# Loading the first acts and gates a pass earlier, and three slots per half in the products of 128 tokens

## The chip, the cores and the metric

The kernel runs on the 8 cores of one Trainium2 chip. There is one launch; the cores do not exchange data, each computes the output rows of its own tokens. The time is the device time in microseconds of the slowest core. Three runs of the kernel before gave 2152.83, 2153.77 and 2157.1 us. Another execution was profiled, 2136.75 us, and the trace is of that one. An engine is named by its short name or its long one: PE is TensorE, DVE VectorE, ACT ScalarE, POOL GpSimd, SP SyncE.

## The reference, cut to what matters

Two layers. Layer 0 mixes tokens by a short convolution, layer 1 by a dilated window attention. Each is followed by the same mixer over 16384 experts, and by a gated embedding.

```python
def peer_channel_mixer(h, w_q, sub_keys, u, v):
    q = (hf @ w_q)...reshape(n_tok, PEER_HEADS, 2, PEER_HALF)
    sub = jnp.einsum('thpc,hpkc->thpk', q, sub_keys)
    ...
    best_s, best_pos = lax.top_k(cand_s, PEER_TOPK)       # 16 experts for each of 8 heads
    gates = jax.nn.softmax(best_s, axis=-1)
    act = jnp.einsum('cd,ced->ce', xb, u[idx])
    a = g * jax.nn.gelu(act, approximate=False)
    return jnp.einsum('ce,ced->cd', a, v[idx])

# layer i
x = x + mixer(rms_norm(x, ...))
x = x + peer_channel_mixer(rms_norm(x, ffn_norm[i]), peer_w_q[i], peer_sub_keys[i], peer_u[i], peer_v[i])
x = x + jax.nn.sigmoid(rms_norm(x, ple_norm[i]) @ ple_w_gate[i]) * (p[i] @ ple_w_proj[i])
```

x has 512 rows of 1024 float32; peer_u and peer_v are 16384 x 1024 float32, 64 MB each and layer.

## The kernel before

**Tokens.** Layer 0 is computed on every core for the 320 tokens that its own output needs (`SEEN`, three tiles of 128, 64 columns of them padding), layer 1 for one tile of 128 (`OWN`, `span.by_rows`). Where the text says "128 tokens", it is `OWN`.

**Weights.** Each product streams its weights in chunks of 1 MB ([128, 2048] float32) into five buffers `raw`; SyncE issues these loads (`load_chunk`, L206), each once the chunk five before it is split. A float32 product is made of three: each chunk is split into a high part (`w_hi`, ScalarE, L226) and the rest (`w_lo`, VectorE, L237), and `three` (L255 to L257) multiplies hi by hi, hi by lo and lo by hi. So the path of a chunk is: load, `w_hi`, `w_lo`, products. The split halves lie in slots. `self.slots` gives how many: two, of which the first chunk of the next product already fills one while the last chunk is multiplied (`led`), or three with `w_hi_<tag>` and `w_lo_<tag>` besides. ScalarE splits chunk k when chunk k - slots is multiplied. `ahead` writes the order on ScalarE and VectorE: the split of chunk k + n ("lead") and then the other work that belongs to chunk k ("follow"), n being the slots less one.

**Experts.** All 16384 experts are multiplied, the gates being zero but for the chosen ones. `expert_acts` is the pass over peer_u (64 chunks, tag pu): products, gelu, and beside it the router on VectorE and ScalarE. From chunk H = 36 on it makes the gates of 8 tokens at a time, a "pair" of quads (one-hot rows on VectorE and ScalarE, 16 small products on TensorE, L1119, copies on ScalarE, L929); `pair_place` says beside which chunk each of the 40 pairs stands. In layer 0 the acts leave in 64 stores of two keys each through a ring of three, the gates in ten stores of 32 tokens each, both to HBM, on ScalarE's queue. `expert_sum` is the pass over peer_v (64 chunks, tag v): SyncE loads acts and gates back in 16 sets of 8 keys, the first set in two halves, VectorE multiplies them (`a_gate`, L1263), ScalarE and VectorE split the product (`a_hi` L1239, `a_lo` L1270), and TensorE multiplies by the chunk. Half a set serves two chunks. Between the two passes all engines meet at a barrier (the end of a `Block`). In layer 1 acts and gates stay in SBUF.

**The products of 128 tokens** are those of `product_rows` with `OWN`, 28 chunks in all: q (queries of the attention, 12 chunks, with the norm and rotation of the heads on VectorE beside it), o (4), pq (queries of the router, 8), and e of layer 1 (4, with the projection's own splits beside it). The passes of layer 1 over peer_u and peer_v have three slots already.

## Time and profile before

| | |
|---|---|
| median of three runs | 2153.77 us (2152.83 to 2157.1) |
| profiled execution | 2136.75 us, span 2135.0 us (core 7) |
| cores, span | 2124.0 to 2135.0 us |
| mean granted TensorE clock | 0.953 to 0.959 |
| TensorE, VectorE, ScalarE busy | 89%, 65%, 49% of the span |
| HBM | 200 GB/s over the span |
| pass over peer_u, layer 0 | about 275 to 800 us |
| pass over peer_v, layer 0 | about 801 to 1282 us |
| stages q, o, pq | 1460 to 1517, 1556 to 1572, 1580 to 1613 us |
| stage e of layer 1 | 2106 to 2126 us |
| start to start of a product of 320 columns | 0.147 us, 0.267 at the lower clock |
| start to start of a product of 512 columns (q, o, pq, e) | 0.234 us, 0.427 at the lower clock |

The page has the span in 40 equal slices of 53 us, each digit a busy share in tenths:

```
PE   5977999999999995999999997796767888989996
DVE  2263379898766653555455534546857889998885
ACT  4333353434777652333333323424546657767774
PEclk9998999999999997999999998898899989999998
```

The eight cores do the same work on other tokens. A row of a timeline names start and length in us, then engine, line, operation, output <- inputs, and in brackets how long the engine had been idle and what released it. Matmuls overlap, so their pace is read from start to start. The granted clock (PEclk) is a share of 2.4 GHz; 0.50 is the lower level, 1.2 GHz.

### The profile page before, as it was taken

The numbers are of one execution on the slowest core, as the hardware profiler recorded it, in microseconds if no ns is written. First come the engines' busy times: TensorE is split into PE (matmuls) and PEld (weight loads), VectorE is DVE, ScalarE is ACT, GpSimd is POOL, SyncE is SP. The second block draws the span as 40 slices with busy tenths as digits, with TensorE's granted clock in tenths as the row PEclk, the third lists the DMA queues.
The fourth block names the chain that finished last, engine by engine and source line by source line (L and its number), as shares of the span: only waits on it lengthen the run. The fifth ranks groups of instructions, "written<-read, shape, count | busy, mean of one in ns | idle before, by whom it ended". The sixth has DMA issues, their size and how long they took to land. (4 is left out here: it accounts for less than half of the span.)

```text
span 2135.0 us, 27916 instructions; the slowest of 8 cores (2124.0 to 2135.0 us)
## 1 busy us (share of the span) xinstructions
PE 1904.4 (89%) x11108; PEld 1739.3 (81%) x11108; DVE 1377.2 (65%) x2326; ACT 1040.8 (49%) x1249; POOL 58.3 (3%) x51
## 2 busy tenths in 40 slices
PE   5977999999999995999999997796767888989996
PEld 4976999999999995999999996575545667777774
DVE  2263379898766653555455534546857889998885
ACT  4333353434777652333333323424546657767774
POOL 0000000001000000000000000000200101000000
PEclk9998999999999997999999998898899989999998
DMA  6223346565566678777777723134166776669994
GB/s 198 99 98 103 136 144 217 195 202 172 190 224 215 235 248 254 233 243 236 238 241 239 261 99 106 70 119 150 67 208 228 276 245 235 226 217 344 340 345 144
DMA packets 108016, 429.20 MB, mean 201 GB/s; under 512 B 8816, under 2 KB 64112, under 8 KB 65392
## 3 DMA queue, kind: packets, MB, share of 16 engines
q1 hardware_dynamic: 89040, 385.48, 53.2%
q10 hardware_dynamic: 18848, 41.95, 5.5%
q8 instruction: 88, 1.44, 0.3%
q14 instruction: 40, 0.33, 0.1%
HBM read 384.94 MB, written 42.47 MB: 200 GB/s over the span
## 5 line engine op out<-in xcount | busy, mean ns | idle before, releaser
L237 DVE TENSOR_TENSOR w_lo<-raw,w_hi 128x2048 fp32r<-128x2048 f32 x236 | 574.6, 2437 | 423.2 <-ACT w_hi L226 386.2
L226 ACT ACTIVATE w_hi<-raw 128x2048 fp32r<-128x2048 f32 x236 | 452.0, 1915 | 354.1 <-PE y L257 195.7
L257 PE MATMUL acc_pu<-h_hi_p,w_lo 128*128 128x320 f32 x1024 | 316.3, 309 | 0.0
L255 PE MATMUL y<-a_hi,w_hi 128*128 128x320 f32 x688 | 215.1, 313 | 26.9 <-DVE a_lo L1270 19.0
L255 PE MATMUL acc_pu<-h_hi_p,w_hi 128*128 128x320 f32 x688 | 215.0, 313 | 1.6 <-PEq L591 1.6
L256 PE MATMUL y<-a_lo,w_hi 128*128 128x320 f32 x688 | 214.7, 312 | 0.0
L257 PE MATMUL y<-a_hi,w_lo 128*128 128x320 f32 x688 | 214.5, 312 | 0.0
L256 PE MATMUL acc_pu<-h_lo_p,w_hi 128*128 128x320 f32 x688 | 212.8, 309 | 0.0
L257 PEld LDWEIGHTS acc_pu<-h_hi_p,w_lo 128*128 128x128 f32 x1024 | 192.3, 188 | 0.0
L879 ACT ACTIVATE acts_ring<-acc_pu 128x320 f32<-128x320 f32 x128 | 56.2, 439 | 225.0 <-PE acc_pu L257 212.2
L255 PEld LDWEIGHTS y<-a_hi,w_hi 128*128 128x128 f32 x688 | 131.1, 191 | 27.4 <-issue 19.2
L237 DVE TENSOR_TENSOR w_lo_v<-raw,w_hi_v 128x2048 fp32r<-128x2048 f32 x42 | 96.3, 2292 | 76.4 <-ACT w_hi_v L226 76.0
L226 ACT ACTIVATE w_hi_v<-raw 128x2048 fp32r<-128x2048 f32 x42 | 80.5, 1917 | 107.3 <-PE y L257 92.1
L256 PEld LDWEIGHTS y<-a_lo,w_hi 128*128 128x128 f32 x688 | 131.1, 191 | 0.0
L257 PEld LDWEIGHTS y<-a_hi,w_lo 128*128 128x128 f32 x688 | 131.0, 190 | 0.0
L255 PEld LDWEIGHTS acc_pu<-h_hi_p,w_hi 128*128 128x128 f32 x688 | 129.3, 188 | 2.0 <-issue 1.7
L256 PEld LDWEIGHTS acc_pu<-h_lo_p,w_hi 128*128 128x128 f32 x688 | 129.3, 188 | 0.0
L1024 DVE TENSOR_SCALAR hot<-iota,picks_turned 128x128 f32<-128x128 f32 x448 | 120.3, 352 | 0.0
L1119 PE MATMUL quad<-hot 128*128 128x128 f32 x896 | 110.7, 276 | 7.9 <-issue 7.1
L1119 PEld LDWEIGHTS quad<-hot 128*128 128x128 f32 x896 | 106.9, 191 | 12.5 <-issue 10.2
L255 PE MATMUL acc_pu<-h_hi_p,w_hi_pu 128*128 128x320 f32 x336 | 105.1, 313 | 0.0
L257 PE MATMUL y<-a_hi,w_lo_v 128*128 128x320 f32 x336 | 103.9, 309 | 0.0
(352 smaller groups left out, 4045.1 us busy)
## 6 DMA issues: line engine op xcount, KB each, us to landing
raw<-in_peer_u SPq DMA_DIRECT2D x128, 1024.0 KB, 6.4
raw<-in_peer_v SPq DMA_DIRECT2D x128, 1024.0 KB, 10.8
expert_acts<-acts_ring ACTq DMA_DIRECT2D x64, 320.0 KB, 3.8
expert_gates<-sub ACTq DMA_DIRECT2D x10, 2048.0 KB, 9.1
a_raw<-expert_acts SPq DMA_DIRECT2D x15, 1280.0 KB, 8.5
a_gate<-expert_gates SPq DMA_DIRECT2D x15, 1280.0 KB, 15.7
raw<-in_peer_wq SPq DMA_DIRECT2D x16, 1024.0 KB, 7.3
raw<-in_a_w_in SPq DMA_DIRECT2D x12, 1024.0 KB, 6.2
```

The lines of the kernel that those rows point to most:

```text
L226: act.activation(self.hi(k), self.raw[:, c % RAW, :], ACT.Copy).then_inc(self.hi_ready, 1)
L237: eng.tensor_tensor(self.lo(k), self.raw[:, c % RAW, :], self.hi(k).bitcast(F32), ALU.subtract).then_inc(self.lo_of[c][0], 1)
L255: pe.matmul(out, lhi, rhi, start=first, stop=False)
L256: pe.matmul(out, lhi, rlo, start=False, stop=False)
L257: return pe.matmul(out, llo, rhi, start=False, stop=last)
L879: act.activation(ring[:, k % RING, b * W:(b + 1) * W], bank[n % 4][:, 0:W], ACT.Gelu).then_inc(out.sem, 1)
L1024: placed = dve.tensor_scalar(oh2[:, q % OHS, r, :], self.iota[:], turned[:, 1, t2:t2 + 1], turned[:, 2, t2:t2 + 1], ALU.is_equal, ALU.mult)
L1119: last = pe.matmul(token, oh1[:, q % OHS, r, :], oh2[:, q % OHS, r, :], start=True, stop=True)
```

## The change

It does four things.

1. In layer 0, at the end of the pass over peer_u, SyncE loads the acts of the first four keys and their gates (`first_loads`) into the part of `sub` that the even groups of gates have left; the last group of gates follows when its store is down. In the pass over peer_v the first half of set 0 is read from there. `a_raw` moves into the rest of `sub`, which is kept for that pass, and `yT` takes the place of `a_gate`, so its padding is set when the last product is done.
2. `room_for_pairs` is two chunks less in layer 0: the 40 pairs stand beside chunks 36 to 59 and no longer 36 to 61.
3. `product_rows` takes three slots for each half when the tile is one of 128 tokens; ScalarE and VectorE then split two chunks ahead. VectorE's split also waits for the product that last read its slot.
4. `slot` gives the three places in another order, so that the chunk that is led lands in one of the two kept ones.

```diff
--- before.py
+++ after.py
@@ -186,8 +186,12 @@
 
 
         slots, first = self.slots[part], self.first_slots[part]
-        step = -1 if slots == 3 and first == 1 else 1
-        return (first + step * k) % slots
+        if slots < 3:
+            return (first + k) % slots
+        places = [first, 1 - first, 2]
+        if self.total % 3 == 2:
+            places = [first, 2, 1 - first]
+        return places[k % 3]
 
     def hi(self, k):
         n = self.slot(0, k)
...
@@ -240,9 +244,9 @@
 
         pe.wait_ge(*self.lo_of[self.chunks + k])
 
-    def ahead(self, total, lead, follow):
-
-        n = self.slots[1] - 1
+    def ahead(self, total, lead, follow, n=None):
+
+        n = n or self.slots[1] - 1
         for k in range(n):
             lead(k)
         for k in range(total):
...
@@ -458,7 +462,7 @@
         out = self.counter("rows_out")
         n = span.n
         with ExitStack() as ctx:
-            self.begin(total, next_src is not None, ctx, tag)
+            self.begin(total, next_src is not None, ctx, tag, (3, 3) if span.by_rows else (2, 2))
             sets = 4 if span.by_rows else 2
             bank = self.banks(f"acc_{tag}", ctx, sets * n)
             with self.nc.Block() as block:
...
@@ -478,7 +482,7 @@
                             heads.root(act, k // 2 - 1)
                         if beside:
                             beside.scalar(act, k)
-                    self.ahead(total, lambda k: self.split_hi(act, (done, n), k), follow)
+                    self.ahead(total, lambda k: self.split_hi(act, (done, n), k), follow, self.slots[0] - 1)
                     if heads:
                         heads.root(act, total // 2 - 1)
 
...
@@ -499,7 +503,7 @@
                             heads.turn(dve, j - 1, bank[(j - 1) % sets * n:], out)
                         if beside:
                             beside.vector(dve, k)
-                    self.ahead(total, lambda k: self.split_lo(dve, k), evacuate)
+                    self.ahead(total, lambda k: self.split_lo(dve, k, (done, n)), evacuate, self.slots[1] - 1)
                     if heads:
                         j = total // 2 - 1
                         heads.turn(dve, j, bank[j % sets * n:], out)
...
@@ -542,7 +546,7 @@
         with ExitStack() as kept, ExitStack() as ctx:
             ring = None if span.by_rows else self.tensor(f"acts_ring{layer}", [P, RING, self.per_store(span) * span.width], ctx=kept)
             weighed = self.tensor(f"weighed{layer}", [P, NKEY, P], ctx=kept) if span.by_rows else None
-            sub = self.tensor(f"sub{layer}", [P, PH * 2 * NKEY if span.by_rows else 2 * NKEY * GT], ctx=ctx)
+            sub = self.tensor(f"sub{layer}", [P, PH * 2 * NKEY if span.by_rows else 2 * NKEY * GT], ctx=ctx if span.by_rows else kept)
             h_hi = self.tensor(f"h_hi_p{layer}", [P, DK, span.room], F32R, ctx)
             h_lo = self.tensor(f"h_lo_p{layer}", [P, DK, span.room], F32R, ctx)
             self.norm(f"p{layer}", 3 + layer, h_hi, h_lo, span)
...
@@ -755,7 +766,7 @@
         groups = units // GROUP
         parts = 4 * groups
         part_place = [n * H // parts for n in range(parts)]
-        room_for_pairs = total - (1 if span.by_rows else 2) - H
+        room_for_pairs = total - (1 if span.by_rows else 4) - H
         pair_place = [H + j * room_for_pairs // pairs for j in range(pairs)]
         slots = (3, 3) if span.by_rows else (3, 2)
         split_ahead, ahead = slots[0], slots[1] - 1
...
@@ -837,8 +848,17 @@
 
                     for r in range(0 if span.by_rows else RING):
                         sp.wait_ge(ring_sem[r].sem, ring_sem[r].base + 16 * (len(range(r, stores, RING)) - 1))
-                    for r in range(0 if span.by_rows else 2):
-                        sp.wait_ge(g_stored[r].sem, g_stored[r].base + 16 * len(range(r, W // GT, 2)))
+                    if not span.by_rows:
+
+                        first_acts, first_gates = self.first_loads(sub)
+                        last = W // GT - 1
+                        sp.wait_ge(g_stored[0].sem, g_stored[0].base + 16 * (last // 2 + 1))
+                        sp.wait_ge(g_stored[1].sem, g_stored[1].base + 16 * (last // 2))
+                        first_in = self.counter("a_first_in")
+                        sp.dma_start(first_acts, acts[0:4].rearrange("i p t -> p i t")).then_inc(first_in.sem, 16)
+                        sp.dma_start(first_gates[:, 0:last, :], gates[0:last, :, 0:4, :].rearrange("c p i t -> p c (i t)")).then_inc(first_in.sem, 16)
+                        sp.wait_ge(g_stored[1].sem, g_stored[1].base + 16 * (last // 2 + 1))
+                        sp.dma_start(first_gates[:, last:last + 1, :], gates[last:last + 1, :, 0:4, :].rearrange("c p i t -> p c (i t)")).then_inc(first_in.sem, 16)
 
                 @block.gpsimd
                 def _(pool):
...
@@ -1150,7 +1170,7 @@
                 s.base += n
             self.end()
 
-    def expert_sum(self, layer, span, v_src, next_src, weighed):
+    def expert_sum(self, layer, span, v_src, next_src, weighed, sub):
 
 
 
...
@@ -1186,7 +1208,9 @@
 
                 def whole(h):
                     g, j = divmod(h, 2)
-                    return weighed[:, h * PER:(h + 1) * PER, :] if span.by_rows else a_raw[:, g % slots, half_of(j), :]
+                    if span.by_rows:
+                        return weighed[:, h * PER:(h + 1) * PER, :]
+                    return first_acts if h == 0 else a_raw[:, g % slots, half_of(j), :]
 
                 with self.nc.Block() as block:
                     @block.sync
...
@@ -1207,8 +1231,6 @@
 
                                 for stored in ring_sem:
                                     sp.wait_ge(stored.sem, stored.base)
-                            if g == 0:
-                                load_part(g, half_of(0), first_in)
                             load_part(g, half_of(1) if g == 0 else slice(0, SET), a_in[r])
                         for g in range(0 if span.by_rows else slots):
                             load_a(g)
...
@@ -1255,11 +1278,12 @@
                                 return
                             g, j = divmod(h, 2)
                             if h == 0:
-                                dve.wait_ge(first_in.sem, first_in.base + 16 * loads)
+                                dve.wait_ge(first_in.sem, first_in.base + 48)
                             else:
                                 dve.wait_ge(a_in[g % slots].sem, a_in[g % slots].base + 16 * loads * (g // slots + 1))
-                            acted = a_raw[:, g % slots, half_of(j), :].rearrange("p i (c t) -> p i c t", t=GT)
-                            gated = gate[:, g % slots].rearrange("p c (i t) -> p i c t", t=GT)[:, half_of(j)]
+                            acted = whole(h).rearrange("p i (c t) -> p i c t", t=GT)
+                            gated = (first_gates.rearrange("p c (i t) -> p i c t", t=GT) if h == 0 else
+                                     gate[:, g % slots].rearrange("p c (i t) -> p i c t", t=GT)[:, half_of(j)])
                             dve.tensor_tensor(acted, acted, gated, ALU.mult).then_inc(a_n.sem, 1)
 
                         def a_split(h):
...
@@ -1308,7 +1332,7 @@
                                     last = self.three(pe, bank[d][:, 0:W], hi[:, w], lo[:, w],
                                                       a_hi[:, g % 2, j, :], a_lo[:, g % 2, j, :], k + b == 0, k * 2 + b == NKEY - 1)
                             last.then_inc(done.sem, 1)
-            for s, n in ((done, total), (first_in, 16 * loads), (a_n, 0 if span.by_rows else 2 * G), (a_hi_n, 2 * G), (a_lo_n, 2 * G), *((r, 16 * loads * G // slots) for r in a_in)):
+            for s, n in ((done, total), (first_in, 0 if span.by_rows else 48), (a_n, 0 if span.by_rows else 2 * G), (a_hi_n, 2 * G), (a_lo_n, 2 * G), *((r, 16 * loads * G // slots) for r in a_in)):
                 s.base += n
             if W < room:
                 padded.base += 1
```

**SyncE's queue between the passes of layer 0.** `lo_ready_dve` is the split that frees a `raw` buffer, `ring_stored` and `gates_stored` are the landed stores of acts and gates. Before:

```order
L206 DMA raw<-in_peer_u 128x2048 [waits lo_ready_dve] x59
L206 DMA raw<-in_peer_v 128x2048 [waits lo_ready_dve] x5
L832 UNCONDITIONAL_BRANCH [waits gates_stored0,ring_stored2,gates_stored1,ring_stored1,ring_stored0]
L1192 UNCONDITIONAL_BRANCH [waits barrier_Pool_Activation_PE_DVE_SP_release]
L1197 DMA a_raw<-expert_acts 128x4x320
L1198 DMA a_gate<-expert_gates 128x10x128
L1197 DMA a_raw<-expert_acts 128x4x320
L1198 DMA a_gate<-expert_gates 128x10x128
L1197 DMA a_raw<-expert_acts 128x8x320
L1198 DMA a_gate<-expert_gates 128x10x256
```

The change (`sub` is named here for the first loads and for what was `a_raw`):

```order
L210 DMA raw<-in_peer_u 128x2048 [waits lo_ready_dve] x59
L210 DMA raw<-in_peer_v 128x2048 [waits lo_ready_dve] x5
L858 DMA sub<-expert_acts 128x4x320 [waits gates_stored0,ring_stored2,gates_stored1,ring_stored1,ring_stored0]
L859 DMA sub<-expert_gates 128x9x128
L861 DMA sub<-expert_gates 128x128 [waits gates_stored1]
L843 UNCONDITIONAL_BRANCH
L1216 UNCONDITIONAL_BRANCH [waits barrier_Pool_Activation_PE_DVE_SP_release]
L1221 DMA sub<-expert_acts 128x4x320
L1222 DMA a_gate<-expert_gates 128x10x128
L1221 DMA sub<-expert_acts 128x8x320
L1222 DMA a_gate<-expert_gates 128x10x256
```

Two loads and the last group's part stand ahead of the barrier, and two loads less behind it; set 1 (the rows of 8 keys, 256 gates) is still behind.

**ScalarE in the stage pq.** `raw_landed` is the chunk's transfer, `rows_done` the product that frees the slot. Before:

```order
L226 ACTIVATE w_hi<-raw 128x2048 [waits raw_landed1]
L226 ACTIVATE w_hi<-raw 128x2048 [waits rows_done,raw_landed2]
L226 ACTIVATE w_hi<-raw 128x2048 [waits rows_done,raw_landed3]
L226 ACTIVATE w_hi<-raw 128x2048 [waits rows_done,raw_landed4]
L226 ACTIVATE w_hi<-raw 128x2048 [waits rows_done,raw_landed0]
L226 ACTIVATE w_hi<-raw 128x2048 [waits rows_done,raw_landed1]
L226 ACTIVATE w_hi<-raw 128x2048 [waits rows_done,raw_landed2]
```

The change:

```order
L230 ACTIVATE w_hi_pq<-raw 128x2048 [waits raw_landed1]
L230 ACTIVATE w_hi<-raw 128x2048 [waits raw_landed2]
L230 ACTIVATE w_hi<-raw 128x2048 [waits rows_done,raw_landed3]
L230 ACTIVATE w_hi_pq<-raw 128x2048 [waits rows_done,raw_landed4]
L230 ACTIVATE w_hi<-raw 128x2048 [waits rows_done,raw_landed0]
L230 ACTIVATE w_hi<-raw 128x2048 [waits rows_done,raw_landed1]
L230 ACTIVATE w_hi_pq<-raw 128x2048 [waits rows_done,raw_landed2]
```

The second split of the stage no longer waits for a product, and each later one waits for a product one chunk older.

**VectorE in the stage pq.** `hi_ready` is ScalarE's split; the copy moves a finished block of 512 columns out. Before:

```order
L488 UNCONDITIONAL_BRANCH [waits barrier_Pool_Activation_PE_DVE_SP_release]
L237 TENSOR_TENSOR w_lo<-raw,w_hi 128x2048 [waits hi_ready] x2
L573 COPY q_rows<-acc_pq 128x512 [waits rows_done]
L237 TENSOR_TENSOR w_lo<-raw,w_hi 128x2048 [waits hi_ready] x2
L573 COPY q_rows<-acc_pq 128x512 [waits rows_done]
L237 TENSOR_TENSOR w_lo<-raw,w_hi 128x2048 [waits hi_ready] x2
L573 COPY q_rows<-acc_pq 128x512 [waits rows_done]
```

The change:

```order
L492 UNCONDITIONAL_BRANCH [waits barrier_Pool_Activation_PE_DVE_SP_release]
L241 TENSOR_TENSOR w_lo_pq<-raw,w_hi_pq 128x2048 [waits hi_ready]
L241 TENSOR_TENSOR w_lo<-raw,w_hi 128x2048 [waits hi_ready]
L241 TENSOR_TENSOR w_lo<-raw,w_hi 128x2048 [waits hi_ready,rows_done]
L577 COPY q_rows<-acc_pq 128x512 [waits rows_done]
L241 TENSOR_TENSOR w_lo_pq<-raw,w_hi_pq 128x2048 [waits hi_ready,rows_done]
L241 TENSOR_TENSOR w_lo<-raw,w_hi 128x2048 [waits hi_ready,rows_done]
L577 COPY q_rows<-acc_pq 128x512 [waits rows_done]
```

Three splits stand ahead of the first copy, where two did.

## Rows read from the trace of the kernel before

**Rows 1.** TensorE's waits, 1300 to 2130 us: line <- released by: us total, times, longest.

```profile
PE acc_q L255 <- DVE w_lo L237: 9.0, 6, 2.0
...
PE acc_pq L255 <- DVE w_lo L237: 4.7, 3, 1.6
...
PE acc_e L255 <- DVE w_lo L237: 3.6, 2, 2.0
...
PE acc_o L255 <- DVE w_lo L237: 2.5, 3, 1.1
```

**Rows 2.** Timeline of TensorE (start us, us, instruction [idle before <-releaser]), 794 to 840 us.

```profile
819.18 0.61 PE L255 MATMUL y<-a_hi,w_hi 128*128 128x320 f32 x1 [19.01 <-DVE a_lo L1270]
...
836.66 0.64 PE L255 MATMUL y<-a_hi,w_hi 128*128 128x320 f32 x1 [7.88 <-DVE w_lo L237]
```

**Rows 3.** Timeline of VectorE, 805 to 840 us.

```profile
814.72 1.49 DVE L1263 TENSOR_TENSOR a_raw<-a_raw,a_gate 128x1280 f32<-128x1280 f32 x1 [19.25 <-DMA a_gate<-expert_gates]
...
832.92 1.49 DVE L1263 TENSOR_TENSOR a_raw<-a_raw,a_gate 128x1280 f32<-128x1280 f32 x1 [9.65 <-DMA a_gate<-expert_gates]
...
834.33 2.28 DVE L237 TENSOR_TENSOR w_lo<-raw,w_hi 128x2048 fp32r<-128x2048 f32 x1
```

**Rows 4.** Timeline of POOL, 790 to 1300 us.

```profile
801.49 0.52 POOL L1225 MEMSET yT<- 128x512 f32 x1 [274.92 <-POOLq L832]
```

**Rows 5.** Timeline of ScalarE, 795 to 810 us.

```profile
800.22 0.89 ACTq L863 DMA_DIRECT2D expert_acts<-acts_ring  x2
```

**Rows 6.** DMAs issued at 801.93 us: queue, count, KB each, us to landing.

```profile
a_gate<-expert_gates SPq DMA_DIRECT2D x1, 640.0 KB, 12.8
```

**Rows 7.** DMAs issued at 803.34 us.

```profile
a_gate<-expert_gates SPq DMA_DIRECT2D x1, 640.0 KB, 15.0
```

**Rows 8.** DMAs issued at 814.11 us.

```profile
a_gate<-expert_gates SPq DMA_DIRECT2D x1, 1280.0 KB, 18.8
```

**Rows 9.** Windows: stretch, us, busy of each engine (x instructions), PEclk, DMA share, GB/s.

```profile
804.00:807.00 3.00, 0.00 (x0) 0.00 (x0) 0.00 (x0) 0.00 (x0) 0.00 (x0) 0.50 0.81 176
1480.00:1482.00 2.00, 2.00 (x6) 1.53 (x5) 1.93 (x4) 0.00 (x0) 0.00 (x0) 0.50 0.72 127
1580.00:1612.00 32.00, 25.77 (x96) 19.19 (x96) 19.41 (x11) 15.32 (x8) 0.00 (x0) 0.91 0.84 291
2020.00:2095.00 75.00, 71.99 (x297) 54.03 (x296) 62.78 (x37) 51.85 (x36) 0.00 (x0) 1.00 1.00 344
```

**Rows 10.** Window inside the pairs of layer 0.

```profile
600.00:640.00 40.00, 40.00 (x298) 40.00 (x297) 26.60 (x63) 28.91 (x57) 0.00 (x0) 1.00 0.74 231
```

**Rows 11.** Timeline of TensorE, 1579 to 1592 us, the stage pq.

```profile
1580.45 0.77 PE L255 MATMUL acc_pq<-w_hi,h_hi_p 128*128 128x512 f32 x1 [1.84 <-PEq L324]
...
1590.17 0.50 PE L255 MATMUL acc_pq<-w_hi,h_hi_p 128*128 128x512 f32 x1 [1.59 <-DVE w_lo L237]
```

**Rows 12.** Timeline of VectorE, 1608 to 1614 us.

```profile
1612.39 0.68 DVE L573 COPY q_rows<-acc_pq 128x512 f32<-128x512 f32 x1
```

**Rows 13.** Timeline of TensorE, 2114 to 2127 us, the stage e.

```profile
2115.85 0.50 PE L255 MATMUL acc_e<-w_hi,h_hi_e 128*128 128x512 f32 x1 [1.67 <-DVE w_lo L237]
...
2120.85 0.51 PE L255 MATMUL acc_e<-w_hi,h_hi_e 128*128 128x512 f32 x1 [1.96 <-DVE w_lo L237]
```

**Rows 14.** Timeline of VectorE, 2120 to 2127 us.

```profile
2125.50 0.69 DVE L1461 COPY gate<-acc_e 128x512 f32<-128x512 f32 x1 [4.70 <-PE acc_e L257]
```

**Rows 15.** Timeline of VectorE, 1466 to 1496 us, the stage q.

```profile
1467.99 2.29 DVE L237 TENSOR_TENSOR w_lo<-raw,w_hi 128x2048 fp32r<-128x2048 f32 x1 [3.44 <-ACT w_hi L226]
...
1476.29 2.29 DVE L237 TENSOR_TENSOR w_lo<-raw,w_hi 128x2048 fp32r<-128x2048 f32 x1
...
1485.37 2.29 DVE L237 TENSOR_TENSOR w_lo<-raw,w_hi 128x2048 fp32r<-128x2048 f32 x1 [1.12 <-ACT w_hi L226]
...
1493.49 2.29 DVE L237 TENSOR_TENSOR w_lo<-raw,w_hi 128x2048 fp32r<-128x2048 f32 x1
```

**Rows 16.** Timeline of VectorE, 1514 to 1515 us, a small instruction.

```profile
1514.28 0.16 DVE L299 TENSOR_TENSOR head_stat_q<-head_stat_q 128x4 f32<-128x4 f32 x1
```

More of the change, by code:

```diff
@@ L581, in peer @@
             ctx.close()
-            self.expert_sum(layer, span, v, next_src, weighed)
+            self.expert_sum(layer, span, v, next_src, weighed, sub)
     def sub_scores(self, qT, keys, keys_sem, sub, layer, span):
```

14 lines of the change are left out of this document (10 added, 4 removed).

## The prediction

> **What bounds the kernel now.** I read the cores first: 2124.0 to 2135.0 us, clocks alike, so one core can stand for all; everything below is core 7, the slowest. The slices of the page then show TensorE near 9 of 10 in both long passes of layer 0 and below that in one dip at the middle and in the whole second half. So a wait of TensorE is worth time almost everywhere, and the question is which ones this change reaches. Who TensorE waits for: [rows 1] lists, from 1300 us on, the products of 128 tokens (acc_q, acc_pq, acc_e, acc_o), which wait for VectorE's split w_lo for 9.0 + 4.7 + 3.6 + 2.5 = 19.8 us. The timeline at the border of the two passes of layer 0 gives the dip: TensorE stands 19.01 us before its first product of the pass over peer_v and 7.88 us before the second chunk [rows 2].
>
> **The border.** VectorE is idle for 19.25 us until the gates landed, and only then weighs the first acts; at 832.92 us it waits again, for the second set, and the split w_lo of chunk 1 stands behind that weighing [rows 3]. The first weighing cannot begin before the barrier between the two blocks in any case. POOL's memset follows it at 801.49 us [rows 4], and ScalarE still issues stores until 800.22 + 0.89 = 801.11 us [rows 5]. The barrier therefore stays near 801.4 us; the change can only move what comes after it.
>
> After it, in the change: SyncE reaches the first loads when the second last store of acts of each ring slot is down. Chunk 61 of 64 ends about two chunks of 7.05 us (48 products, 0.147 us from start to start) before 800.2, at 786; store, landing and SyncE's own last load of peer_v put the issue near 790 us. 640 KB of acts and a like amount of gates landed 12.8 us after issue in the trace before [rows 6], so they are in near 803 us, a little behind the barrier. Weighing, ScalarE's a_hi and VectorE's a_lo took 819.18 - 814.72 = 4.5 us [rows 2, 3]; TensorE starts near 807.5 instead of 819.18. That looks like 11.7 us, but is not what is gained, since chunk 0 lasts only some 9 us (7.05, and a start at the lower clock) and chunk 1 then waits.
>
> What is late next is the weighing at 832.92: it needs the acts and gates of set 1, 2.5 MB, which are still issued behind the barrier, and VectorE queues w_lo of chunks 1, 2 and 3 behind it. Of before's five MB issued from 801.5 us the four parts of set 0 were in at 803.3 + 15.0 = 818.3 us [rows 7] and set 1 at 814.1 + 18.8 = 832.9 us [rows 8]. So set 0 cost 16.8 us, of which half is no longer there: 8.4 us. Set 1 lands near 824.5, chunk 1 starts 3.74 us later (836.66 - 832.92) at 828.3 us: **8.4 us gained** out of 26.9 of waiting. The lower clock is paid twice as before: it is already at 0.50 in 804 to 807 us [rows 9], 4 us after the last product. Bounds: nothing, if set 1 lands when it did; and 836.66 - 817 = 19 us, if it lands within chunk 0. I take the share of bytes, because all parts share the queue. Padding yT now waits for the last product: a memset of 0.52 us [rows 4] beside four copies each on ScalarE and VectorE, hidden; uncovered it costs 0.5.
>
> **Pairs placed in 24 chunks instead of 26.** Two-pair chunks become 16 of 24 where they were 14 of 26. In this stretch TensorE is busy 40.00 of 40 us, VectorE 26.60, ScalarE 28.91 [rows 10]. Three pairs in two chunks are 19.4 us of TensorE (14.1, and 1.77 a pair); ScalarE's share of that is 14.0, and at most two thirds of it, 9.4, fall into the two-pair chunk of 10.6 us. The work on TensorE is the same in sum: cost 0, and the last store of gates leaves some 14 us earlier, which is what lets the first loads go ahead of the barrier.
>
> **Three slots in the four products of 128 tokens** (28 chunks of 12 products of 512 columns). With two slots ScalarE may split chunk k+2 only when chunk k is multiplied, then VectorE follows: 1.9 + 2.2 us against 2.81 us for a chunk (12 starts at 0.234). Every other chunk waits. With three, the split runs one chunk earlier, 2.81 us more room where under 2 were short: the waits go, unless VectorE itself is the bound. Stage by stage:
> - pq (8 chunks): starts at 1580.45 (at the lower clock, done at 1585.7), 1585.62, then 1590.17 with 1.59 idle [rows 11]. Starts of chunks 2, 4 and 6 lose 1.74 + 1.84 + 1.82; the last copy starts at 1612.39 [rows 12] though its product ended at 1610.9, since the split of the next stage's chunk stood ahead: 1.5. VectorE's 8 splits and 4 copies are 20.3 us of 25. Sum **6.9**.
> - e of layer 1 (4 chunks, nothing behind): chunk 2 starts at 2115.85 for 2114.0, chunk 3 at 2120.85 for 2116.8 [rows 13], and runs into the lower clock (4.6 us instead of 3.05). The copy after it starts at 2125.50 [rows 14], for 2119.9: **5.5**. I take chunk 3 at the full clock, since pq holds it over gaps of 1.6 us (0.91 over the stage, its slow start included [rows 9]); at the lower one it gives 3.9.
> - o (4 chunks): chunk 1 still waits for a split that cannot start earlier; the two waits after it, 0.47 + 1.33 between starts (2.5 of idle with the first one [rows 1]): **1.8**.
> - q (12 chunks): here VectorE normalises heads between the splits. From its split at 1476.29 to that at 1493.49 are 17.20 us for four chunks, with 1.12 idle [rows 15]: 8.04 us of work for two chunks, 4.02 per chunk against 2.81. So VectorE becomes the bound. I laid its list out by these durations: the split of chunk 2 follows that of chunk 1 at once instead of 3.44 us later, at 1467.99 [rows 15], chunk 5's comes 3.0 earlier, then each two chunks take 8.04 where they took 8.6; the tail has one split more in it. End at 1512.3 for 1516.8: **4.5**.
>
> Bounds for the four: nothing, if something else binds; above, the 19.8 of [rows 1] and some 4 of tails. The extra wait for rows_done on VectorE's split asks for what hi_ready already implied. If each cost as much as a small VectorE instruction, 0.16 us [rows 16], it would matter in q alone, 12 x 0.16 = 1.9 us; I take 0.
>
> TensorE's clock may take part in this. In q the granted clock is 0.50 (1.2 of 2.4 GHz) in 1480 to 1482 us with TensorE busy in all of it [rows 9], after a wait of about 2 us [rows 1]. In q that costs nothing, VectorE being the bound, so no gain is counted there either. The Trainium skill (TensorE: Matmul & The Clock Gate, the section on HAM oscillation) says that idle gaps bring the half rate back and that closing them keeps the clock up; by it e would give its 5.5 and q not dip again. The trace agrees in part: three gaps of about 1.6 us in pq brought no fall.
>
> **Sum.** 8.4 + 6.9 + 5.5 + 1.8 + 4.5 = 27.1 us. The profiled execution took 2136.75 us (span 2135.0), 17 less than the median of the three runs, 2153.77; what is saved are waits in both, so I subtract: 2109.6 for a profiled execution like that one, **2126.6 for the median**.
>
> **Rivals.**
> - The second wait stays whole. Set 1 lands at 832.9 as before because the first loads only move the queue's backlog. For: they are issued at 790, and their tail can reach past 801. Against: 1.3 MB less is then issued after the barrier. Gain 18.7: 2135.1 us. Chance 0.15.
> - It goes nearly whole. Set 1 lands by 817, chunk 1 follows chunk 0. For: the window from 2020 to 2095 us moved 344 GB/s [rows 9], at which 3.9 MB take 11.4 us. Against: with gates in the queue the trace shows 176 GB/s in 804 to 807 us. Gain 37.7: 2116.1 us. Chance 0.12.
> - Transfers bind the products of 128 tokens. At 344 GB/s one chunk of 1 MB is 3.05 us, more than TensorE's 2.81; pq needs the keys and chunks 5 to 7 after its start. At 291 GB/s, which the stage shows on average [rows 9], a chunk is 3.6 us, and eight of them take 6.3 us back: 2132.9 us. Against: no wait for raw is listed in these stages, and five chunks are ahead. Chance 0.08. (The Trainium skill, DMA: Bandwidth & Descriptors, Specifications, puts a core's HBM share at about 358 GB/s; the trace's 344 agrees, and by 358 a chunk would be 2.93 us, costing pq 1 us.)
> - Slower: the denser pairs. If a two-pair chunk needs more of ScalarE or VectorE than TensorE's 10.6 us, all 16 lengthen. To eat 27.1 us each must stall 1.7, so ScalarE needs over 12.3 us where at most 9.4 are seen; at 12.6 the time would be 2158.7 us. Nothing but the one-hot rows' chained waits speaks for it. Chance 0.03.
> - The loads are hidden and the slots are not used (no change, 2153.8): 0.02.
>
> **Chances.** The forecast, gain 21 to 34, has 0.60; the rivals 0.15, 0.12, 0.08, 0.03, 0.02. Cases on the fast side give 0.95, and I move a little to both other sides for what is not in the list: faster by over 0.2% 0.93 (0.2%, 4.3 us, being about what a measurement of this kernel can tell from no change), within 0.04, slower 0.03. The range goes past both first rivals by the scatter of the runs (4 us): 2113 to 2140.
>
> **What would show it.** Right: TensorE's first product of the pass over peer_v near 807, its second chunk near 828 behind a weighing that waits for a_gate; no wait of acc_pq, acc_e for w_lo but the first; in q VectorE without idle and TensorE waiting for it; TensorE at 40 of 40 in the pairs. Wrong: a set 1 that lands at 817 or at 833; waits for raw in pq; gaps at quad; a q stage over 52 us.

## The result, and the profile after

The change makes the kernel faster: 2135.12 us median (2126.05 to 2204.12, 11 runs) against 2157.1 us of the kernel before in the same rounds (2151.7 to 2162.78, 11 runs). The ratio is 0.9903, 95% interval 0.9882 to 0.9924, so 16 to 25 us are gone, about 1%. The forecast of 2126.6 had the sign, and its range of 2113 to 2140 holds the time. The largest term of its sum, the border with 8.4 us, was wrong, though, and that the time lies in the range is in part luck.

The executions of one kernel differ in a third clock level, 0.81, that cores fall to at times (last section). Where a few microseconds matter, cores with a mean granted clock of 0.952 or more, of all executions, are put together below and called undisturbed. They have little of that level, but not none: core 1 of the next profile, at 0.952, has 60 us of it. The kernel before without any of it is at 0.958, the changed one at 0.954 to 0.956, so the mark lets more of it into the former: with the mark at 0.956 the kernel before has 2129.4 and 2133.7 us in the two sets of the experiments, instead of 2132.3 and 2135.1. A difference of under 3 us between undisturbed cores is therefore not told from none.

The profiled execution of the changed kernel took 2140.95 us, and its cores are not alike in clock. (A line each: core, span, mean granted clock; of the view by cores.)

```profile
core 1: 2115.7 us, clock 0.952
core 7: 2138.8 us, clock 0.936
die 0 (median of its cores): 2118.8 us, clock 0.950
die 1 (median of its cores): 2134.9 us, clock 0.936
```

So core 7 cannot be set against core 7 of before as it is. Of TensorE's waits (us in total, times, longest) these answer to [rows 1] and to the border:

```profile
PE y L259 <- DVE a_lo L1294: 17.0, 2, 14.2
PE y L259 <- DVE w_lo L241: 13.5, 10, 9.7
PE acc_q L259 <- DVE w_lo L241: 3.4, 2, 2.0
PE acc_q L259 <- DVE w_lo_q L241: 2.7, 2, 1.9
PE acc_e L259 <- DVE w_lo L241: 1.4, 1, 1.4
```

acc_pq and acc_o no longer wait for w_lo, acc_q waits 6.1 us, acc_e 1.4. At the border, core 7, TensorE's two waits are 14.21 and 9.66 us where they were 19.01 and 7.88 [rows 2]:

```profile
811.26 0.31 PE L261 MATMUL acc_pu<-h_hi_p,w_lo 128*128 128x320 f32 x1
825.79 0.61 PE L259 MATMUL y<-a_hi,w_hi 128*128 128x320 f32 x1 [14.21 <-DVE a_lo L1294]
...
845.08 0.64 PE L259 MATMUL y<-a_hi,w_hi 128*128 128x320 f32 x1 [9.66 <-DVE w_lo L241]
```

VectorE there, as in [rows 3]: three weighings that each wait for their transfer, and w_lo of chunk 1 behind the third.

```profile
821.32 1.49 DVE L1287 TENSOR_TENSOR sub<-sub 128x1280 f32<-128x1280 f32 x1 [14.46 <-DMA sub<-expert_gates]
...
829.88 1.49 DVE L1287 TENSOR_TENSOR sub<-sub,a_gate 128x1280 f32<-128x1280 f32 x1 [4.24 <-DMA a_gate<-expert_gates]
...
841.33 1.49 DVE L1287 TENSOR_TENSOR sub<-sub,a_gate 128x1280 f32<-128x1280 f32 x1 [7.12 <-DMA a_gate<-expert_gates]
842.74 2.29 DVE L241 TENSOR_TENSOR w_lo<-raw,w_hi 128x2048 fp32r<-128x2048 f32 x1
```

SyncE's queue shows when the first loads left:

```profile
792.81 7.37 SPq L210 DMA_DIRECT2D raw<-in_peer_v  x2
811.02 0.38 SPq L858 DMA_DIRECT2D sub<-expert_acts  x1
811.45 0.51 SPq L859 DMA_DIRECT2D sub<-expert_gates  x1
812.00 0.66 SPq L861 DMA_DIRECT2D sub<-expert_gates  x1
```

They were to leave 10 us ahead of the last product; they leave 0.6 us before its end (811.57). ScalarE's queue says why. The last store of acts that SyncE waits for is the one of 797.54, and it stands behind the last store of gates, 2 MB, of 790.99. Even the gelu waits for that ring slot to be down.

```profile
790.99 0.45 ACTq L889 DMA_DIRECT2D expert_gates<-sub  x1
...
797.54 0.37 ACTq L883 DMA_DIRECT2D expert_acts<-acts_ring  x1
...
811.09 0.96 ACT L899 ACTIVATE acts_ring<-acc_pu 128x320 f32<-128x320 f32 x2 [6.08 <-DMA expert_acts<-acts_ring]
```

Over the eight cores the first loads left 0.6 to 6.5 us before the end of the last product. On every core the gates' store leaves about 21 us and this store of acts about 14 us ahead of that end; the range comes from how long the acts take to land, 7.5 to 13.5 us.

### The profile page after: what moved, and what is told of

Read it like the earlier page. It is cut to its first block and busy times, and to the rows that moved or that the text cites. A ratio compares the mean times of both kernels' runs of the same rounds, so it can differ in the third digit from the quotient of the medians.

```text
span 2138.8 us, 27937 instructions; the slowest of 8 cores (2115.7 to 2138.8 us)
## 1 busy us (share of the span) xinstructions
PE 1924.4 (90%) x11108; PEld 1760.9 (82%) x11108; DVE 1376.9 (64%) x2326; ACT 1040.1 (49%) x1249; POOL 58.2 (3%) x51
## 5 line engine op out<-in xcount | busy, mean ns | idle before, releaser
L241 DVE TENSOR_TENSOR w_lo<-raw,w_hi 128x2048 fp32r<-128x2048 f32 x227 | 553.2, 2439 | 419.2 <-ACT w_hi L230 378.5
L230 ACT ACTIVATE w_hi<-raw 128x2048 fp32r<-128x2048 f32 x227 | 434.4, 1914 | 329.1 <-PE y L261 194.8
L259 PE MATMUL y<-a_hi,w_hi 128*128 128x320 f32 x688 | 214.8, 312 | 23.9 <-DVE a_lo L1294 14.2
L261 PEld LDWEIGHTS acc_pu<-h_hi_p,w_lo 128*128 128x128 f32 x1024 | 197.0, 192 | 0.0
L1139 PEld LDWEIGHTS quad<-hot 128*128 128x128 f32 x896 | 106.9, 191 | 13.8 <-issue 10.4
L260 PE MATMUL acc_pu<-h_lo_p,w_hi_pu 128*128 128x320 f32 x336 | 105.9, 315 | 0.0
## 6 DMA issues: line engine op xcount, KB each, us to landing
raw<-in_peer_v SPq DMA_DIRECT2D x128, 1024.0 KB, 11.2
a_gate<-expert_gates SPq DMA_DIRECT2D x15, 1280.0 KB, 18.2
```

Of the source, the lines that this page charges most:

```text
L230: act.activation(self.hi(k), self.raw[:, c % RAW, :], ACT.Copy).then_inc(self.hi_ready, 1)
L241: eng.tensor_tensor(self.lo(k), self.raw[:, c % RAW, :], self.hi(k).bitcast(F32), ALU.subtract).then_inc(self.lo_of[c][0], 1)
L259: pe.matmul(out, lhi, rhi, start=first, stop=False)
L260: pe.matmul(out, lhi, rlo, start=False, stop=False)
L261: return pe.matmul(out, llo, rhi, start=False, stop=last)
L1139: last = pe.matmul(token, oh1[:, q % OHS, r, :], oh2[:, q % OHS, r, :], start=True, stop=True)
```

## The experiments

All of them were timed in five rounds beside the kernel before, in two sets of four; the first four lines of the table are one set, the last four the other. "Undisturbed" is the median span of undisturbed cores over all executions, beside that of the kernel before in the same set.

| kernel | ratio, 95% interval | undisturbed cores, before |
|---|---|---|
| three slots alone | 0.995, 0.9883 to 1.0018 | 2120.5, 2132.3 |
| early load alone | 1.0022, 0.9971 to 1.0073 | 2130.8, 2132.3 |
| change, first loads freed | 0.9894, 0.9848 to 0.994 | 2115.8, 2132.3 |
| change, splits ahead | 0.9836, 0.9768 to 0.9905 | 2101.9, 2132.3 |
| the change once more | 0.9889, 0.9843 to 0.9934 | 2118.9, 2135.1 |
| change, freed and splits ahead | 0.9793, 0.9753 to 0.9834 | 2103.7, 2135.1 |
| before, splits ahead | 0.9968, 0.993 to 1.0007 | 2126.0, 2135.1 |
| three slots in q and e alone | 0.9971, 0.9931 to 1.001 | 2128.6, 2135.1 |

The border in the traces, means over the eight cores of one execution in us: TensorE's wait before the pass over peer_v, the start of the weighing of set 1 after the last product of peer_u, TensorE's wait before chunk 1, and the two waits together.

| kernel | first wait | set 1 weighed at | second wait | both |
|---|---|---|---|---|
| before | 17.4 | 29.7 | 6.7 | 24.1 |
| the change, first profile | 9.9 | 27.9 | 12.4 | 22.3 |
| the change once more | 8.8 | 26.4 | 11.9 | 20.7 |
| early load alone | 8.7 | 27.1 | 13.1 | 21.8 |
| change, first loads freed | 8.1 | 26.8 | 12.9 | 21.1 |
| change, splits ahead | 10.1 | 27.4 | 0 | 10.1 |
| freed and splits ahead | 8.3 | 26.3 | 0 | 8.3 |
| before, splits ahead | 18.2 | 31.9 | 0 | 18.2 |
| three slots alone | 17.3 | 29.5 | 6.3 | 23.6 |
| three slots in q and e alone | 18.6 | 31.3 | 6.9 | 25.5 |

The last two have the border of the kernel before, and so show how far two executions differ: 23.6 to 25.5 us of waiting, against 20.7 to 22.3 in the four with the early load and the old order.

### The two parts alone

Three slots per half alone: `slot`, `ahead` and `product_rows` of the change in the kernel before.

> The kernel before with the three slots in the products of 128 tokens alone; loads and pairs stay as before. Theory A (the border gives almost nothing, the stages give what they show in the trace of the change): q 4.5 to 5.5, o 0.5 to 1.8, pq 5.2 to 6.9, e 5.0 us less, 15 to 19 together, ratio to the kernel before 0.991 to 0.993. Theory B (denser work of TensorE is paid back by a lower granted clock in the pass over peer_u that follows pq): 5 to 10 us less, ratio 0.995 to 0.998, with the granted clock under 0.93 over the pass over peer_u of layer 1 on every die.

The early load alone is the change without

```diff
-            self.begin(total, next_src is not None, ctx, tag, (3, 3) if span.by_rows else (2, 2))
+            self.begin(total, next_src is not None, ctx, tag)
```

> The change with two slots in the products of 128 tokens: only the first loads, the pairs in 24 chunks and the moved tiles. Theory A (SyncE reaches the first loads only when the acts of chunk 61 have landed, and they stand behind the 2 MB of the last gates on ScalarE's queue; the second wait stays): 1 to 4 us less than before, ratio 0.998 to 0.9995; SyncE issues the first loads within 2 us of the end of the pass over peer_u. The prediction's own step: 8.4 us less, ratio 0.996, issue 10 us ahead of that end.

Undisturbed cores give 11.8 us to the slots and 1.5 us to the early load, the latter within what they can tell; both timed intervals hold 1, so by the timing alone neither part is told from no change. With the early load alone the first loads leave 1.4 to 5.8 us ahead of the last product's end, where theory A had said within 2, and the two waits give 2.3 us.

The stages show the slots better, as their four stages are alike on every core at full clock. From the first product of a stage to the first product behind it, q goes from 56.8 to 52.2, o from 20.4 to 19.3, pq from 33.1 to 26.4, e from 20.1 to 14.7 us (means of the cores at full clock). That is 17.8 us, in the range of theory A, of which the span keeps less: the pass over peer_u of layer 1, from its first product to the first over peer_v, takes 285.3 us instead of 281.2, though its work is the same. So theory B has a part in it too, but its granted clock there goes from 0.958 to 0.940 on most cores, and not under 0.93. The window of its first 80 us, core 2 (us, then busy time and count of PE, PEld, DVE, ACT, POOL, then PEclk, DMA share, GB/s), in the kernel before and in the changed one once more:

```profile
1620.70:1701.80 81.10, 66.88 (x286) 52.55 (x287) 69.54 (x132) 51.87 (x41) 6.54 (x1) 0.96 0.74 260
```

```profile
1605.60:1690.90 85.30, 70.71 (x287) 55.52 (x288) 69.62 (x132) 51.94 (x41) 6.56 (x1) 0.90 0.74 250
```

The same instructions, the same work of VectorE, 4.2 us more at a lower granted clock. TensorE has the same wait ahead of chunk 3 in both kernels, 10 us into the pass, and its first product behind it takes 0.50 us before and 0.80 after:

```profile
1634.01 0.50 PE L255 MATMUL acc_pu<-w_hi,h_hi_p 128*128 128x512 f32 x1 [3.27 <-DVE w_lo L237]
```

```profile
1618.96 0.80 PE L259 MATMUL acc_pu<-w_hi,h_hi_p 128*128 128x512 f32 x1 [3.25 <-DVE w_lo L241]
```

Before, the clock stays at 1.00 there and first falls to 0.50 at 32.4 us into the pass, for 3.4 us. In the changed kernel it falls at 12.7 us, in this wait, for 6.8 us, and at 33.2 us for 6.8 us again. Over the whole pass 34.1 us are at 0.50 instead of 23.9. Why the same wait brings a fall in one kernel and not in the other, these runs do not show.

### The change with the first loads freed

SyncE's wait for the last stores of all ring slots, which stood ahead of the first loads, is put behind them; ahead of them stands only the wait for the two stores that they read.

```diff
-                    for r in range(0 if span.by_rows else RING):
-                        sp.wait_ge(ring_sem[r].sem, ring_sem[r].base + 16 * (len(range(r, stores, RING)) - 1))
...
+                        for r in range(2):
+                            sp.wait_ge(ring_sem[r].sem, ring_sem[r].base + 16)
...
...
                         sp.dma_start(first_gates[:, last:last + 1, :], gates[last:last + 1, :, 0:4, :].rearrange("c p i t -> p c (i t)")).then_inc(first_in.sem, 16)
+                        for r in range(RING):
+                            sp.wait_ge(ring_sem[r].sem, ring_sem[r].base + 16 * (len(range(r, stores, RING)) - 1))
```

> The change, but SyncE waits ahead of the first loads only for the stores that they read (the first two stores of acts, nine groups of gates) and for the rest of the stores behind them. Theory A: the first loads leave some 8 to 20 us ahead of the end of the pass, the first weighing follows the barrier at once, TensorE starts 4 to 6 us after the barrier instead of 12; but the second wait, which VectorE's queue order makes (set 1 is weighed ahead of w_lo of chunk 1), takes most of it back: 1 to 4 us less than the change. Rival, the whole border is bound by the number of bytes on the queues: set 1 lands when it did and the total is the change's within 1 us. Rival, the wait of SyncE was all that was missing: 6 us or more less than the change.

The loads now leave 11.2 us ahead of the last product's end on core 7 (799.0), where the prediction had put them. SyncE's and VectorE's rows:

```profile
787.76 0.38 SPq L858 DMA_DIRECT2D sub<-expert_acts  x1
788.19 0.58 SPq L859 DMA_DIRECT2D sub<-expert_gates  x1
792.61 5.25 SPq L861 DMA_DIRECT2D sub<-expert_gates  x1
...
803.91 1.49 DVE L1289 TENSOR_TENSOR sub<-sub 128x1280 f32<-128x1280 f32 x1 [9.65 <-DMA sub<-expert_gates]
...
826.09 1.49 DVE L1289 TENSOR_TENSOR sub<-sub,a_gate 128x1280 f32<-128x1280 f32 x1 [7.72 <-DMA a_gate<-expert_gates]
827.50 2.28 DVE L241 TENSOR_TENSOR w_lo<-raw,w_hi 128x2048 fp32r<-128x2048 f32 x1
```

The first loads are in at 803.9, as forecast, and the first wait becomes 8.1 us on the mean of the cores. But against the early load alone, whose first loads leave 3.3 us ahead of that end on the mean of the cores, so 8 us later, that is only 0.6 us, and set 1 is weighed at 26.8 us after the last product instead of 27.1. The late issue was a true fault of the step and cost next to nothing. In sum undisturbed cores gain 16.5 us, where the change gains 16.2 in its own set: the first rival of the expectation describes it.

The DMA engines are nearly full here. Core 0 of this kernel, from 788 us on and then up to the weighing of set 1 (the columns as above):

```profile
788.00:800.00 12.00, 10.87 (x75) 10.60 (x73) 2.29 (x1) 1.75 (x4) 0.00 (x0) 1.00 0.95 270
800.00:825.00 25.00, 9.21 (x48) 8.97 (x48) 6.27 (x5) 6.14 (x4) 0.00 (x0) 0.71 0.97 283
```

The same with the early load alone, core 0:

```profile
788.00:800.00 12.00, 12.00 (x84) 12.00 (x83) 3.51 (x2) 2.62 (x4) 0.00 (x0) 1.00 0.88 288
800.00:825.00 25.00, 10.56 (x55) 10.06 (x53) 5.97 (x4) 6.58 (x5) 0.00 (x0) 0.76 0.96 267
```

The 16 DMA engines are 0.95 and 0.97 busy, where they were 0.88 and 0.96. On the mean of the cores, over the 11.2 us ahead of the last product's end, the share is 0.70 in the kernel before, 0.85 with the early load alone and 0.96 here; from that end to the weighing of set 1 it is 0.89, 0.94 and 0.94. The stretch ahead of the barrier still holds the stores of gates and acts and two chunks of peer_v, and with them there is little room for the early parts. An estimate from these shares: the kernel before had 0.30 of 11.2 us free there, 3.4 us, and not the 8.4 us that the forecast moved into it.

The Trainium skill (DMA: Bandwidth & Descriptors, Issuing engines are not separate DMA queues) says that transfers started by different engines run on the same 16 DMA engines and interleave, and that starting them on several engines at once saves only the time to start them. The trace agrees that they share: ScalarE's store of acts that is issued 7 us ahead of the end lands after 9.0 us with SyncE's first loads in flight beside it, and after 5.2 with the early load alone (means of the cores). The share of the engines is read from the rows; that it, and not the form of these transfers, sets the landing of set 1 was not tried by itself.

### The change with the splits ahead of the weighings

VectorE and ScalarE split chunks 1 and 2 before they weigh the second half of set 0, and chunk 3 before they weigh set 1. VectorE's part:

```diff
                         def follow(k):
+                            if k == 0 and not span.by_rows:
+                                a_gate(1)
+                                a_split(1)
                             if k % 2:
+                                if k == 1:
+                                    a_gate(2)
                                 a_split(k // 2 + 2)
                                 a_gate(k // 2 + 3)
-                        for h in range(2):
+                        for h in range(2 if span.by_rows else 1):
                             a_gate(h)
                             a_split(h)
-                        a_gate(2)
```

> The change, but at the start of the pass over peer_v VectorE and ScalarE split chunks 1 and 2 ahead of weighing the second half of set 0, and chunk 3 ahead of weighing set 1. Theory A (the second wait is made by VectorE's order, not by a transfer that chunk 1 needs): chunk 1 follows chunk 0 without idle, the wait of 9.7 to 14.7 us and one start at the lower clock go, 10 to 15 us less than the change. Rival, bytes bound the border: chunk 2 or 4 waits for a_lo instead and less than 5 us are gained.

The second wait is gone on all eight cores; from its first product on TensorE has no idle time in the whole pass. Set 1 is weighed no earlier than in the changed kernel (27.4 us). VectorE, core 0, the splits of chunks 1 and 2, then the weighings of set 0's second half and of set 1:

```profile
807.75 1.49 DVE L1296 TENSOR_TENSOR a_lo<-sub,a_hi 128x1280 fp32r<-128x1280 f32 x1 [1.34 <-ACT a_hi L1262]
809.55 2.29 DVE L241 TENSOR_TENSOR w_lo<-raw,w_hi 128x2048 fp32r<-128x2048 f32 x1 [0.31 <-ACT w_hi L230]
811.76 2.28 DVE L241 TENSOR_TENSOR w_lo_v<-raw,w_hi_v 128x2048 fp32r<-128x2048 f32 x1
815.39 1.50 DVE L1289 TENSOR_TENSOR sub<-sub,a_gate 128x1280 f32<-128x1280 f32 x1 [1.35 <-DMA a_gate<-expert_gates]
...
825.47 1.49 DVE L1289 TENSOR_TENSOR sub<-sub,a_gate 128x1280 f32<-128x1280 f32 x1 [2.17 <-DMA a_gate<-expert_gates]
```

The split of chunk 1 is done at 811.84 us, while TensorE multiplies chunk 0 (from 809.38 us on), and 13.6 us before set 1 is weighed. So chunk 1 never needed set 1. Half a set serves two chunks, and set 0's second half serves chunks 2 and 3. The split of chunk 1 only stood behind a weighing that it has nothing to do with. This is the cause of the second wait, in the kernel before as in the changed one. The pass over peer_v lasts 455.0 us instead of 468.9 (means of the cores, the second against the profile of the change once more): 11.9 of waiting, and 2 of products at the lower clock behind it. Against the kernel before in their own sets, undisturbed cores gain 30.4 us with this order and 16.2 without it; of the 14.2 between them the border's traces show 12.7, the first wait being 1.3 us longer here.

### The change once more, and both edits on it

The changed kernel again, as the yardstick of the second set.

> The changed kernel once more, on the chip and in the rounds of the others, as their yardstick. The four kernels so far have undisturbed cores (granted clock 0.952 or more) of 2132.3 us before, 2120.5 with three slots alone, 2130.8 with the early load alone. If the two parts add up, the change's undisturbed cores take 2132.3 - 11.8 - 1.5 = 2119.0 us. If the early load and the denser products work on each other, it is another value, by more than 2 us.

It took 2124.89 us median (2123.95 to 2143.84, 6 runs). Undisturbed cores take 2118.9 us, the 2119.0 of the sum, but the kernel before is 2.8 us slower in this set than in the other (2135.1 to 2132.3), so the gain is 16.2 and the parts' sum 13.3; whether they act on each other is within what the sets differ by. In this profile all cores are at 0.954 to 0.956 and none has any of the third level, so this trace, not the first, is what the prediction's steps are held against below. TensorE at the border, core 7, the core that the prediction worked with:

```profile
806.48 0.61 PE L259 MATMUL y<-a_hi,w_hi 128*128 128x320 f32 x1 [7.29 <-DVE a_lo L1294]
826.54 0.63 PE L259 MATMUL y<-a_hi,w_hi 128*128 128x320 f32 x1 [10.71 <-DVE w_lo L241]
```

With the first loads freed and the splits ahead together:

> The change, with SyncE's first loads freed of the wait for the last stores of acts, and with VectorE and ScalarE splitting chunks 1 and 2 ahead of the later weighings. With the order alone the two waits of TensorE at the border were 10.1 + 0 us (mean of 8 cores), with the free loads alone 8.1 + 13.2. Theory 1, the first wait is set by the time of issue, the second by VectorE's order alone: 8.1 + 0, undisturbed cores 2 us under the 2101.9 of the order alone. Theory 2, the transfers are saturated from about 800 us on: chunks 2 and 3 then wait for set 1 or for raw chunks instead, and undisturbed cores stay at 2102 or above.

```profile
788.68 0.38 SPq L858 DMA_DIRECT2D sub<-expert_acts  x1
...
807.81 0.60 PE L259 MATMUL y<-a_hi,w_hi 128*128 128x320 f32 x1 [7.92 <-DVE a_lo L1298]
```

This is the lowest median and ratio of all that were run, 2108.5 us (2107.15 to 2235.95, 7 runs) and 0.9793, though the interval overlaps that of the order alone. The waits are 8.3 + 0, as theory 1 says. Whether freeing the loads adds anything to the order is not told by these runs: its undisturbed cores are 31.4 us under before, those of the order alone 30.4, in different sets.

### The same order in the kernel before

> The kernel before, with the order of VectorE and ScalarE alone changed: chunks 1 and 2 are split ahead of the weighings of set 0's second half and of set 1. Theory 1, the second wait is VectorE's order: it goes, the first stays at 17.4 us (mean), undisturbed cores 2132.3 - 6.7 = 2125.6 us. Then the early load is worth 17.4 - 10.1 = 7.3 us once the order is right, where it is worth 1.8 with the old order. Theory 2, the second wait is the transfers' (set 1 is simply not there): TensorE gets through chunk 1 and waits 6 to 7 us at chunk 2 or 4 instead, and the time stays at 2132.

The second wait goes here too, 18.2 + 0, and undisturbed cores gain 9.1 us; the timed interval, 0.993 to 1.0007, still holds 1. With the order right, the early load takes 18.2 to 10.1 us: 8.1 us. With the old order it took both waits together from 24.1 to 21.8: 2.3 us. In these traces the early load gives its gain only where nothing behind the first chunk waits for set 1.

```profile
815.86 0.61 PE L255 MATMUL y<-a_hi,w_hi 128*128 128x320 f32 x1 [16.91 <-DVE a_lo L1272]
```

### Three slots in q and e alone

```diff
-            self.begin(total, next_src is not None, ctx, tag, (3, 3) if span.by_rows else (2, 2))
+            self.begin(total, next_src is not None, ctx, tag, (3, 3) if span.by_rows and tag[0] in "qe" else (2, 2))
```

> The kernel before, with three slots per half in the products q and e alone; o and pq keep two. Three slots everywhere took 4.1 us back in the second layer's pass over peer_u (281.2 to 285.3 us on every core, with the granted clock at 0.50 for 6.8 us more behind its second chunk). Theory 1, that comes from the denser pq in front of it, which moves where the clock falls: here the pass takes 281.2, q 4.6 and e 6.3 us less than before, and undisturbed cores are at 2132.3 - 10.9 = 2121.4 us, within 1 us of three slots everywhere. Theory 2, it comes from q or from anything else: the pass takes 285.3 and the cores are at 2125.5.

On the four cores that have nothing of the third level in it (2 to 5), the pass over peer_u of layer 1 takes 281.2 us again, though it has the new places of the slots: theory 1 holds, the 4.1 us come with the denser o and pq ahead of it. But undisturbed cores are at 2128.6, not 2121.4: 6.5 us under before, where 10.9 was expected. Most of the difference has the same nature one stage earlier: o, with two slots as before, takes 23.3 us instead of 20.4. Core 2, the stretch of o before and here:

```profile
1555.60:1576.00 20.40, 12.06 (x49) 8.67 (x49) 12.06 (x13) 10.11 (x8) 0.00 (x0) 0.97 0.70 258
```

```profile
1552.60:1575.90 23.30, 13.96 (x49) 10.53 (x49) 11.97 (x13) 10.10 (x8) 0.00 (x0) 0.79 0.61 225
```

The same 49 instructions, at a granted clock of 0.79. In both cases a stage that ends earlier moves where the stretches at 0.50 fall in what follows it, here o, there the pass over peer_u.

## Why the prediction was right or wrong

The steps against the changed kernel once more, gains in us, means of the cores:

| step | predicted | measured |
|---|---|---|
| border | 8.4 | 3.4 (24.1 - 20.7); 1.8 in the first profile |
| pq | 6.9 | 6.7 |
| e | 5.5 | 5.3 |
| o | 1.8 | 1.1 |
| q | 4.5 | 4.6 |
| pass over peer_u, layer 1 | 0 | -4.1 |
| pass over peer_v, layer 1 | 0 | -1.6 |

**The slots.** q, pq and e were right to 0.2 us, and with the mechanism that the text gives: no wait of acc_pq for w_lo, and q bound by VectorE with 7.4 us of TensorE's idle time left. e's chunk 3 ran at the full clock, as was taken, and of the two falls to 0.50 inside q before one is left. In o the size was off; the first 5 us of its products now run at 0.50, where before none did, which the working did not have.

**The border.** The step that failed is "set 0 cost 16.8 us, of which half is no longer there: 8.4 us. Set 1 lands near 824.5, chunk 1 starts 3.74 us later". That chunk 1 starts with the landing of set 1 was right; the size of the gain was not. Set 1 is weighed 3.3 us earlier (29.7 to 26.4), not 8.4: the share of the bytes was taken as if the stretch ahead of the barrier had room for them, but the DMA share there was 0.70 already, which leaves 3.4 us by the estimate above.

The size was also read from one core. "So one core can stand for all" holds for the spans and not for the border: in the kernel before, set 1 was weighed 25.4 to 32.7 us after the last product, and core 7 was the latest of the eight. On core 7 alone the waits went from 26.9 to 18.0 us in the changed kernel once more and to 23.9 in its first profile, 8.9 and 3.0 us; the first looks like the forecast, and the mean of the cores is what tells that it is not.

The rival that the first loads only move the queue's backlog describes the border better than the forecast did. Its time, 2135.1, is the median that was measured, but by chance: it took the border for 0, left out what layer 1 took back, and started from a median 3.3 us lower than the one of these rounds.

The issue "near 790" was wrong as well. The working counted the landing of an ordinary store behind chunk 61 and not the 2 MB store of gates that stands ahead of it on ScalarE's queue. The freed loads show that this was worth no more than about 1 us of waiting: their 21.1 lies between the 20.7 and 22.3 of the changed kernel.

The text saw that w_lo of chunk 1 stands behind the weighing for set 1 and took that as given. It did not ask whether chunk 1 needs set 1; that question was worth 9 us in the kernel before and 14 in the changed one (undisturbed cores).

**The lower clock.** "The lower clock is paid twice as before" held for the border. What had no step in the sum is the same clock in a stage that the change does not touch: 4.1 us in layer 1's pass over peer_u, as the slots alone show. The 1.6 us in the pass over peer_v (200.3 to 201.9) are scattered between cores and not shown to come from the change: the kernel before with the splits ahead, which changes nothing in layer 1, takes 202.3 us there.

**The pairs.** Right at no cost: up to the last product, the pass over peer_u of layer 0 takes 524.6 us before and after on cores at full clock.

**The sum.** With the measured terms it is 17.7 + 3.4 - 4.1 - 1.6 = 15.4 us, and mean spans of the eight cores went from 2131.2 to 2117.4, 13.8. Undisturbed cores of many executions give 16.2. The timed medians of the slowest core differ by 22.0 (16 to 25 by the interval). The median also holds stretches at the clock level of the last section, which the undisturbed cores mostly lack. How much of the 22 they are is open. The forecast's 27.1 is too high by 5 us against the medians, but by 11.7 against its own steps: 5.0 at the border, 5.7 in the two passes of layer 1, the rest in o, pq and e. That the time fell within the range is so far luck: 6.6 us of the measured gain are in none of the steps.

## What to carry over

When a transfer is loaded earlier, follow not only its own landing but what stands second: ask of each instruction queued behind a wait whether it needs what is waited for, since to move it ahead may be worth more than the earlier load. Read the room ahead of a barrier from the DMA share there before bytes are counted as saved, and read it, like a landing, on all cores. Price a denser stretch in the stages behind it too, by the granted clock of the same instructions.

## What was not expected of the hardware

**A third clock level.** Besides 1.00 and 0.50 of 2.4 GHz, some cores show a granted clock of 0.81 with TensorE busy throughout. Core 7 of the first profile of the change, and of the second, in a stretch whose instructions are those of before:

```profile
400.00:450.00 50.00, 50.00 (x332) 50.00 (x332) 44.02 (x119) 19.57 (x21) 9.02 (x2) 0.94 0.55 192
```

```profile
400.00:450.00 50.00, 50.00 (x343) 50.00 (x342) 45.42 (x147) 19.57 (x21) 4.63 (x1) 1.00 0.61 206
```

Eleven products fewer in 50 us. Core 7 spent 242 us of the first profile at 0.81 and none of the second, and in the profile of the early load alone cores 2 and 3 spent 394 us there while the other six spent none. It comes in pairs of cores (0 and 1, 2 and 3, and so on), the kernel before included: the mean clock of the runs compared was 0.947 before, 0.946 with three slots alone, 0.947 with the early load alone, 0.946 with the freed loads, and in the other set 0.951 before and 0.952 with the change. So there is no sign that the denser kernels bring it about, and none that the change pays its gain back by it. The Trainium skill (TensorE: Matmul & The Clock Gate, Seeing it yourself) tells of a peak-current limiter that takes a die to 13/16 of the clock; 0.81 is that level, and what the runs show is that pairs of cores had it while the other pair of the die did not.

**A small store behind a large one.** The 320 KB of acts that were issued at 797.54, behind the 2 MB of gates of 790.99, took 13.5 us to land, the longest of the five stores around it (here the view of that line, 785 to 830 us). In the changed kernel once more the store at this place took 7.4 to 12.4 us over the eight cores, the one just ahead of the gates 2.6 to 4.7 and the one after it 4.1 to 6.0.

```profile
DMA to landing us min/median/max: 6.4/7.7/13.5
```
